# Second block: turns, index scores and the compressed-key turn placed inside the gate and feature projections

### What is the reference?

```python
def hybrid_layer(x, norm_w, w_in, w_out, ...):
    h = rmsnorm_2(x, norm_w)
    p = split_cols(h @ w_in)
    o_a = dsa_mixer(rope(p['a_q']), rope(p['a_k']), p['a_v'], rope(p['a_qi']), rope(p['a_ki']), p['a_wi'])
    o_b = nsa_mixer(rope(p['b_q']), p['b_kc'], p['b_vc'], rope(p['b_ks']), p['b_vs'], rope(p['b_kw']), p['b_vw'], p['b_g'], ...)
    o_c = shortconv_mixer(p['c_b'], p['c_c'], p['c_x'], conv_w)
    o_d = pool_mixer(p['d_u'], pool_w, pool_scale)
    mixed = concatenate([silu(p['a_gate']) * o_a, silu(p['b_gate']) * o_b,
                         silu(p['c_gate']) * o_c, silu(p['d_gate']) * o_d])
    return x + mixed @ w_out

def dsa_mixer(q, k, v, qi, ki, wi):            # for each block of 128 queries:
    logits = einsum('bqhd,bsd->bqhs', qi, ki) * IDX_DIM ** -0.5          # index scores, 8 heads
    score = einsum('bqhs,bqh->bqs', relu(logits), wi * IDX_HEADS ** -0.5)
    _, idx = top_k(where(causal, score, -inf), 128)
    # softmax attention of q over the chosen keys alone

def nsa_mixer(...):                            # attention over compressed, selected and window keys
    k_cmp = rope(compress(kc_tok, w_cmp_k))    # 31 blocks of 32 tokens
    v_cmp = compress(vc_tok, w_cmp_v)
    ...
```

### What was edited?

The turns of a are placed inside the projection ag (before chunks 2 and 6), the first block's index scores and the turns of b inside f0 (before chunks 1, 3, 5 and 7), the second block's scores inside bg, the third's inside f1, and the turn of the compressed keys inside f2 (before chunk 6). All of these now use the bank half that their host doesn't use. f0 moves ahead of bg, and ScalarE's order of emptying follows. As hosts alternate between the halves, pool and wo0 also change halves. No arithmetic is added or taken away. In `project(name, act, before)` a function given for chunk k runs ahead of the slab that starts with chunk k; a slab holds two chunks for ag and bg and one for f0, f1 and f2.

```diff
--- before.py
+++ after.py
@@ -1376,10 +1376,12 @@
         "h_t0": by_dve, "h_t1": by_dve,
         "za0": tok(w_in, 0, A_W // 2), "za1": tok(w_in, A_W // 2, A_W // 2),
         "zb0": tok(w_in, Z_B, B_W // 2), "zb1": tok(w_in, Z_B + B_W // 2, B_W // 2),
-        "a_t0": turned, "a_t1": turned, "ix10": turned, "ix11": turned,
-        "ag": feat(Z_AGATE, 256), "b_t0": turned, "b_t1": turned, "ix20": turned, "ix21": turned,
-        "bg": feat(Z_BGATE, 256), "cmp": turned, "f0": feat(Z_C), "ix30": turned, "ix31": turned,
-        "f1": feat(Z_C + W512), "f2": feat(Z_C + 2 * W512), "cmp_t": turned,
+        "a_t0": dict(turned, inside="ag"), "a_t1": dict(turned, inside="ag"), "ag": feat(Z_AGATE, 256),
+        "ix10": dict(turned, inside="f0"), "ix11": dict(turned, inside="f0"),
+        "b_t0": dict(turned, inside="f0"), "b_t1": dict(turned, inside="f0"), "f0": feat(Z_C),
+        "ix20": dict(turned, inside="bg"), "ix21": dict(turned, inside="bg"), "bg": feat(Z_BGATE, 256), "cmp": turned,
+        "ix30": dict(turned, inside="f1"), "ix31": dict(turned, inside="f1"), "f1": feat(Z_C + W512),
+        "cmp_t": dict(turned, inside="f2"), "f2": feat(Z_C + 2 * W512),
         "pool": by_dve, "wo0": wo(0), "wo1": wo(1),
     }
     L = Layer(nc, m, s, groups, layer)
@@ -1482,21 +1484,35 @@
                                      kit[32 * r:32 * r + 32, 0:(i + 1) * P], start=True, stop=True)
                 last.then_inc(s["banks_full"], 1)
 
-            pe.wait_ge(s["a_ready"], 1)
-            L.turn(pe, "a_t0", [(b, t * P, src) for t in range(TT) for b, src in enumerate(
-                (za[:, t, 0:P], za[:, t, P:2 * P], dup[:, 0, t, :], dup[:, 1, t, :]))])
-            L.turn(pe, "a_t1", [(b, t * P, za[:, t, A_QI + b * P:A_QI + (b + 1) * P]) for t in range(TT) for b in range(2)])
-            L.emptied(pe, "a_t1")
-            index_scores(1, 0)
-            index_scores(1, 1)
-            L.project(pe, "ag", ht)
-            pe.wait_ge(s["b_ready"], 1)
-            L.turn(pe, "b_t0", [(b, t * P, src) for t in range(TT) for b, src in enumerate(
-                (zb[:, t, 0:P], zb[:, t, P:2 * P], dup[:, 2, t, :], dup[:, 3, t, :]))])
-            L.turn(pe, "b_t1", [(0, t * P, zb[:, t, B_KC:B_KC + P]) for t in range(TT)])
-            index_scores(2, 0)
-            index_scores(2, 1)
-            L.project(pe, "bg", ht)
+            def turn_a(k):
+                pe.wait_ge(s["a_ready"], 1)
+                if k == 0:
+                    L.turn(pe, "a_t0", [(b, t * P, src) for t in range(TT) for b, src in enumerate(
+                        (za[:, t, 0:P], za[:, t, P:2 * P], dup[:, 0, t, :], dup[:, 1, t, :]))])
+                else:
+                    L.turn(pe, "a_t1", [(b, t * P, za[:, t, A_QI + b * P:A_QI + (b + 1) * P]) for t in range(TT) for b in range(2)])
+
+            def turn_b(k):
+                pe.wait_ge(s["b_ready"], 1)
+                if k == 0:
+                    L.turn(pe, "b_t0", [(b, t * P, src) for t in range(TT) for b, src in enumerate(
+                        (zb[:, t, 0:P], zb[:, t, P:2 * P], dup[:, 2, t, :], dup[:, 3, t, :]))])
+                else:
+                    L.turn(pe, "b_t1", [(0, t * P, zb[:, t, B_KC:B_KC + P]) for t in range(TT)])
+
+            def turn_cmp():
+                pe.wait_ge(s["cmp_ready"], 1)
+                L.begin(pe, "cmp_t")
+                t_.matmul(L.banks("cmp_t")[:, 0, 0:NCMP], kcmp[0:NCMP].rearrange("p a e -> p (a e)"), ident[0:NCMP, 0:NCMP],
+                          start=True, stop=True).then_inc(s["banks_full"], 1)
+
+            def first_index():
+                L.emptied(pe, "a_t1")
+                index_scores(1, 0)
+
+            L.project(pe, "ag", ht, {2: lambda: turn_a(0), 6: lambda: turn_a(1)})
+            L.project(pe, "f0", ht, {1: first_index, 3: lambda: index_scores(1, 1), 5: lambda: turn_b(0), 7: lambda: turn_b(1)})
+            L.project(pe, "bg", ht, {2: lambda: index_scores(2, 0), 6: lambda: index_scores(2, 1)})
             pe.wait_ge(s["blocks_ready"], 1)
             pe.wait_ge(s["small_loaded"], n_small)
             L.begin(pe, "cmp")
@@ -1505,15 +1521,8 @@
                     last = t_.matmul(L.banks("cmp")[0:NCMP, b, 0:HD2], blocks[r, j, :], wcmp[r, j, :],
                                      start=j == 0, stop=j == CLEN - 1)
             last.then_inc(s["banks_full"], 1)
-            L.project(pe, "f0", ht)
-            index_scores(3, 0)
-            index_scores(3, 1)
-            L.project(pe, "f1", ht)
-            L.project(pe, "f2", ht)
-            pe.wait_ge(s["cmp_ready"], 1)
-            L.begin(pe, "cmp_t")
-            t_.matmul(L.banks("cmp_t")[:, 0, 0:NCMP], kcmp[0:NCMP].rearrange("p a e -> p (a e)"), ident[0:NCMP, 0:NCMP],
-                      start=True, stop=True).then_inc(s["banks_full"], 1)
+            L.project(pe, "f1", ht, {1: lambda: index_scores(3, 0), 4: lambda: index_scores(3, 1)})
+            L.project(pe, "f2", ht, {6: turn_cmp})
             L.attend(pe, A, 0, U, finished=4)
             pe.wait_ge(s["pooled"], 1)
             L.begin(pe, "pool")
@@ -1566,23 +1575,23 @@
             empty("a_t0", [(qat, bank[:, 0:2, :], ACT.Copy, HD2 ** -0.5), (kat, bank[:, 2, :], ACT.Copy, 1.0), (kit, bank[:, 3, :], ACT.Copy, 1.0)])
             empty("a_t1", [(qit, L.banks("a_t1")[:, 0:2, :], ACT.Copy, 1.0)])
             a.activation(sg, zb[:, :, B_G:B_G + 12], ACT.Sigmoid).then_inc(s["gated"], 1)
+            empty("ag", [(fm[:, 0:2, :], L.banks("ag")[:, 0:2, :], ACT.Silu, 1.0)])
             relu_of(0)
             relu_of(1)
-            empty("ag", [(fm[:, 0:2, :], L.banks("ag")[:, 0:2, :], ACT.Silu, 1.0)])
             bank = L.banks("b_t0")
             empty("b_t0", [(qbt, bank[:, 0:2, :], ACT.Copy, HD2 ** -0.5), (kst, bank[:, 2, :], ACT.Copy, 1.0), (kwt, bank[:, 3, :], ACT.Copy, 1.0)])
             empty("b_t1", [(kcv, L.banks("b_t1")[:, 0, :], ACT.Copy, 1.0)])
+            empty("f0", [(fm[:, 4:8, :], L.banks("f0"), ACT.Copy, 1.0)])
             relu_of(2)
             relu_of(3)
             empty("bg", [(fm[:, 2:4, :], L.banks("bg")[:, 0:2, :], ACT.Silu, 1.0)])
             bank = L.banks("cmp")
             empty("cmp", [(kcmp[0:NCMP, 0, :], bank[0:NCMP, 0, 0:HD2], ACT.Copy, 1.0), (vcmp[0:NCMP, 0:HD2], bank[0:NCMP, 1, 0:HD2], ACT.Copy, 1.0), (vcmp[0:NCMP, HD2:], bank[0:NCMP, 1, 0:HD2], ACT.Copy, 1.0)])
-            empty("f0", [(fm[:, 4:8, :], L.banks("f0"), ACT.Copy, 1.0)])
             relu_of(4)
             relu_of(5)
             empty("f1", [(fm[:, 8:10, :], L.banks("f1")[:, 0:2, :], ACT.Copy, 1.0), (fm[:, 10:12, :], L.banks("f1")[:, 2:4, :], ACT.Silu, 1.0)])
+            empty("cmp_t", [(kcmpt, L.banks("cmp_t")[:, 0, 0:NCMP], ACT.Copy, 1.0)])
             empty("f2", [(fm[:, 12:14, :], L.banks("f2")[:, 0:2, :], ACT.Copy, 1.0), (fm[:, 14:16, :], L.banks("f2")[:, 2:4, :], ACT.Silu, 1.0)])
-            empty("cmp_t", [(kcmpt, L.banks("cmp_t")[:, 0, 0:NCMP], ACT.Copy, 1.0)])
             A.steps(0, U, (3, A.copy), (0, A.exp))
             L.square_right(act, 1, junk)
```

### Where does the old version spend its time?

The page is one execution under the profiler, slowest core; times in us unless marked ns, Lnnn a source line. Parts: engine busy times, 40 slices in busy tenths (PEclk is TensorE's granted clock), DMA queues, the critical chain, the costliest instruction groups (busy, mean ns, idle before and its releaser), DMA issues. The chain is left out here.

```text
span 2902.3 us, 38743 instructions
## 1 busy us (share of the span) xinstructions
PE 2706.6 (93%) x14204; PEld 2196.5 (76%) x14204; DVE 1076.0 (37%) x1936; ACT 758.2 (26%) x1469; POOL 1868.5 (64%) x1562
## 2 busy tenths in 40 slices
PE   6999999999999997999999999999998998989987
PEld 5788776877888886788777778888887875677755
DVE  4452555211210113344374310310112487526783
ACT  3331564100120201341465100120111214212251
POOL 5647223888898995748420888898886772366704
PEclk9999999999999998999999999999998997989988
DMA  4323101333233233323100233223234320142202
GB/s 122 102 56 83 33 8 27 87 94 92 91 98 95 94 98 77 113 66 82 46 8 9 82 92 98 88 95 98 95 97 84 89 79 28 33 86 76 80 1 73
DMA packets 159284, 214.77 MB, mean 74 GB/s; under 512 B 51696, under 2 KB 69360, under 8 KB 159088
## 3 DMA queue, kind: packets, MB, share of 16 engines
q1 hardware_dynamic: 120336, 207.27, 24.3%
q10 hardware_dynamic: 38752, 4.95, 1.4%
HBM read 210.06 MB, written 2.10 MB: 73 GB/s over the span
## 5 line engine op out<-in xcount | busy, mean ns | idle before, releaser
L293 POOL TENSOR_TENSOR weight_parts<-weight_ring,zero 128x512 fp32r<-128x512 f32 (+3 forms) x736 | 790.2, 1074 | 735.5 <-PE ps L376 368.4
L296 POOL TENSOR_TENSOR weight_parts<-weight_ring,weight_parts 128x512 fp32r<-128x512 f32 (+4 forms) x804 | 1062.6, 1322 | 129.4 <-ACT weight_parts L304 71.0
L378 PE MATMUL ps<-h_feature_major_high,weight_parts 128*128 128x512 f32 x2304 | 589.4, 395 | 17.9 <-POOL weight_parts L293 11.6
L378 PEld LDWEIGHTS ps<-h_feature_major_high,weight_parts 128*128 128x128 f32 x2304 | 431.3, 189 | 124.4 <-POOL weight_parts L293 19.4
L376 PE MATMUL ps<-weight_parts,h_feature_major_high 128*128 128x512 f32 (+3 forms) x1920 | 438.4, 368 | 18.7 <-POOL weight_parts L293 7.8
L376 PEld LDWEIGHTS ps<-weight_parts,h_feature_major_high 128*128 128x128 f32 x1920 | 341.7, 192 | 71.3 <-POOL weight_parts L293 8.2
L378 PE MATMUL ps<-h_feature_major_low,weight_parts 128*128 128x512 f32 x1152 | 311.5, 393 | 0.0
L376 PE MATMUL ps<-weight_parts,ut_high 128*128 128x512 f32 x1024 | 254.7, 390 | 0.0
L378 PEld LDWEIGHTS ps<-h_feature_major_low,weight_parts 128*128 128x128 f32 x1152 | 218.5, 190 | 46.5
L376 PE MATMUL ps<-weight_parts,h_feature_major_low 128*128 128x512 f32 (+3 forms) x960 | 231.6, 364 | 0.0
L524 PE MATMUL ps<-arena 64*128 64x512 f32 (+9 forms) x704 | 179.4, 509 | 49.6 <-ACT probs L619 29.4
(11 more groups left out here) (255 smaller groups left out, 2912.9 us busy)
## 6 DMA issues: line engine op xcount, KB each, us to landing
weight_ring<-in_w_in SPq DMA_DIRECT2D x272, 256.0 KB, 2.6
weight_ring<-in_w_mlp SPq DMA_DIRECT2D x256, 256.0 KB, 2.7
weight_ring<-in_w_out SPq DMA_DIRECT2D x64, 256.0 KB, 2.5
weight_ring<-in_w_mem_kv SPq DMA_DIRECT2D x32, 256.0 KB, 2.7
weight_ring<-in_w_diff_o SPq DMA_DIRECT2D x32, 256.0 KB, 2.7
weight_ring<-in_w_in SPq DMA_DIRECT2D x32, 170.0 KB, 2.4
weight_ring<-in_w_in SPq DMA_DIRECT2D x32, 168.0 KB, 2.2
weight_ring<-in_w_in SPq DMA_DIRECT2D x32, 163.0 KB, 2.2
```

Of the source, the lines that this page charges most:

```text
L293: self.nc.gpsimd.tensor_tensor(high, raw, self.m["zero"][:].broadcast_to([P, raw.shape[1]]), ALU.add).then_inc(self.s["slab_high"], 1)
L296: self.nc.gpsimd.tensor_tensor(low, raw, high.bitcast(F32), ALU.subtract).then_inc(self.s["slab_split"], 1)
L378: last = self.nc.tensor.matmul(banks[:, t, :], w[:, cut], h, **ends)
```

### How long did it take before?

| What | us |
|---|---|
| Time before, median of 3 runs (2900.97 to 2902.9) | 2902.8 |
| The profiled execution: time / span | 2904.73 / 2902.3 |
| Busy in the span: PE / POOL / DVE / ACT | 2706.6 / 1868.5 / 1076.0 / 758.2 |
| Second layer of the second block, 2297 to 2411 us (114 us): PE busy / DVE busy / POOL busy | 104.79 / 92.21 / 81.63 |
| The same stretch: PE waits for ACT to empty turns / index scores before it goes on (sum) | 3.8 + 0.9 / 2.9 |
| PE waits for ACT at the start of attention | 1.8 |
| First turn group to attention's first PE row | 2297.08 to 2411.14 |
| PE: index scores of block 1, both quads | 1.15 |
| ACT: two rectifications of 128x1024 / two of 128x1536 / two of 128x2048 | 1.92 / 2.80 / 3.65 |

### What happened to the run time?

The kernel now needs 0.65% more time.

The changed kernel took 2919.72 us (median of 4 runs, 2918.43 to 2921.34) against 2901.89 us before (median of 4 runs): a ratio of 1.0065, 95% interval 1.0052 to 1.0078. It is 17.8 us slower. The profiled execution took 2918.43 us, its span is 2916.5 us.

What follows compares the result with a forecast made beforehand. VectorE was to replace TensorE as the bound before attention: 4.7 us beyond its slack plus 4 beside GpSimd gave 8.7, less 2.15 at pooling, net 6.5 us a layer, 13 over two: 2915.5 us, range 2907.5 to 2921.5.

Steps and rivals of the forecast that it cites:

- The late scores: First choice's second quad on VectorE: behind four gate slabs, three of f0 and the a turns, it starts 13.9 us later.
- the later choices wait for nothing more: VectorE's top-k choices after the first: forecast to have no further wait for scores, so no further delay.
- The slack: VectorE before attention: its 9.23 us of slack is used up by the later scores, leaving 4.7 us of delay.
- GpSimd beside VectorE: VectorE's sums before attention: GpSimd's weight splits beside them cost, say, 4 us in all in each layer.
- seven sums at 0.6 us: VectorE's choices: some seven sums that ran alone each lose about 0.6 us beside GpSimd, say 4 in all.
- GpSimd now splits weights without a pause: Reason given for VectorE's dearer sums: 1242 ns for 384 elements against 485 for 256.
- What comes back behind attention: Pooling matmul behind attention: it changes bank half and no longer waits for the last close, giving back 2.15 us.
- TensorE's end: TensorE's last projection before attention: forecast to end near 2397.5 us instead of 2409.
- 2.7 us at the lower clock: TensorE behind its first two waits: about 2.7 us at the lower clock was to go with them.
- attention's wait of 1.78 us: TensorE at attention: this 1.78 us, part of its 9.4 us of waits in a layer, was to go.
- The sum: Whole kernel: attention 8.7 us later, less 2.15 us, net 6.5 us a layer, 13 over two layers; 2915.5 us.
- The way to the other side: Strongest faster case: scores as early as before, attention 9.2 us earlier, 2.15 us twice, 2880 us; faster had chance 0.05.
- The rival, TensorE's clock: From the experiments' theory B: TensorE's lower clock after its long idle time costs the time; no chance given.

### Why was the prediction right, and which of its terms were mis-sized?

**The main cause.** The change makes the kernel slower because VectorE ends this stretch after it, and no longer TensorE. VectorE makes three top-k choices here, about 95 us of work behind the second quad of index scores of the first choice. Before, it was done 9.23 us ahead of TensorE. With the turns and scores inside the projections that second quad started 24.6 us behind the last token-major projection instead of 10.2: 14.4 us late. VectorE's work from there grew from 95.3 to 103.2 us. 14.4 + 8.0 - 9.2 is 13.2, and attention's first maximum came 13.1 us later (127.8 us against 114.7). TensorE, which had been rid of its waits, stood idle for 23.08 us. With the turns of a and the scores of block 1 ahead of the first gate again, the turns of b inside that gate and the scores of block 2 inside the first feature projection, the first maximum came after 111.6 us and the kernel took 2888.64 us, 0.36% less than the kernel before, measured beside it; the change as made took 0.65% more. With the order of the change kept and GpSimd's splits narrowed to 8 columns, VectorE took 86.5 us instead of 103.2 and the kernel 2887.24 us. So both parts of the cause are shown, the late scores and the longer work.

**The late scores: right.** The prediction counted the slabs and turns that now stand ahead of the second quad and got a delay of 13.9 us; it was 14.4. That "the later choices wait for nothing more" held: the second block's scores were ready 5.4 us before VectorE took them. It does not hold in every order. With the turns of a and the first scores alone moved back to their early place, VectorE waited 15.19 and 3.40 us for the scores of the second block instead, its first maximum came after 127.9 us, and the kernel took 2922.15 us. Moving the first group of scores back alone gained nothing; moving the second one forward as well was worth 16.2 us a layer.

**The slack: right.** The 9.23 us were used up whole; the first maximum follows the last instruction of the third choice with no wait.

**GpSimd beside VectorE: right in kind, mis-sized.** The prediction put 4 us a layer on VectorE's sums being slowed by GpSimd's splits. It was 8.0. The step that failed is the count of what is slowed: seven sums at 0.6 us. Copies, the mask's addition, the scaling that writes the choice, and the rotation of the compressed keys pay as well. By stretches, after minus before: second quad of choice 1, +2.2; its copy and mask, +0.8; writing choice 1, +0.8; scores of choice 2 with copy and mask, -1.8; writing it, +0.2; rotating the compressed keys, +1.8; scores of choice 3 with copy and mask, +4.0. That is 8.0. With the splits narrowed to 8 columns the whole stretch fell from 103.2 to 86.5 us. So the splits cost VectorE 16.7 us after the change. If the same 182 instructions would need 86.5 us without full splits in the kernel before, too, which was not run, they cost 8.8 us there (95.3 less 86.5), and the difference is the growth that was measured.

The reason given, "GpSimd now splits weights without a pause", doesn't hold as it stands. The waits of GpSimd from 2294 to 2400 us (us in total, times, longest us), in the kernel before and then in the changed one, became more and shorter:

```profile
POOL weight_parts L293 <- PE ps L378: 28.8, 20, 9.6
```

```profile
POOL weight_parts L293 <- PE ps L378: 21.3, 26, 4.1
```

In the stretch from the second quad to the first maximum GpSimd was even busy for less, 63.00 us instead of 78.78, as after the change its last split ended 21.9 us before the first maximum; and still VectorE's busy time rose from 84.79 to 92.66 us. What counts is where GpSimd's pauses fall. The timeline of POOL in the kernel before shows three that mattered:

```profile
2310.10 1.09 POOL L293 TENSOR_TENSOR weight_parts<-weight_ring,zero 128x512 fp32r<-128x512 f32 x1 [9.62 <-PE ps L378]
...
2327.76 1.72 POOL L293 TENSOR_TENSOR weight_parts<-weight_ring,zero 128x512 fp32r<-128x512 f32 x1 [6.98 <-PE ps L378]
...
2368.37 1.59 POOL L293 TENSOR_TENSOR weight_parts<-weight_ring,zero 128x512 fp32r<-128x512 f32 x1 [4.37 <-PE ps L378]
```

TensorE's turns and waits held back the split buffers, so GpSimd stood still for 9.62 us until 2310.10, just while VectorE added up the first choice (2305.04 to 2309.77), for 6.98 us until 2327.76, when it wrote that choice (2327.40), and for 4.37 us until 2368.37, while it rotated the compressed keys and began the third choice (2365.19). The waits that the change took away had been quiet time for VectorE. Where the turns of a and the first scores stood ahead of the first gate again, GpSimd stood still for 9.58 us again, and VectorE went from the second quad to the copy behind it in 2.63 us, as in the kernel before; in the changed kernel it took 4.79 us. After the change GpSimd's longest pause is 4.1 us, and it falls on choice 2, whose sums did become cheaper (1242 to 857 ns).

The Trainium skill, "SBUF — State Buffer", section "Who interferes with whom", states that a VectorE instruction with two SBUF inputs contends with a GpSimd instruction that reads SBUF, and that copies and scalings in a two-port mode contend as well, while one with a single SBUF input outside those modes doesn't. The traces agree: the two-input sum of 512 elements takes 752 ns beside the narrowed splits and 1503 ns beside full ones, the copy of 128 elements 228 against 1004 ns, and the search for eight maxima over 256 elements takes 428 ns where GpSimd is busy for 11.79 of 17 us (2325 to 2342 us of the changed kernel) and 429 ns with the splits narrowed.

**What comes back behind attention: right in kind, a little small.** The prediction had 2.15 us a layer for the pooling product, which no longer waits for the last close. From the first maximum to wo0 the changed kernel took 3.75 us less in the first layer and 2.37 in the second. The traces of the four further kernels that were run, all with the exchanged halves, have 92.4 to 92.6 us there in the first layer and 91.0 to 92.4 in the second, 2.2 to 3.9 less than before; what makes them differ by 1.5 us was not looked for. Beyond it, with no wait just ahead, wo0's first four products take 1.16 us instead of 2.22, at a granted clock of 1.00 (2511 to 2518 us) instead of 0.76 (2504 to 2511 us in the kernel before). With the halves alone exchanged the layers were 3.5 and 4.1 us shorter in the trace, and the timed gain was 3.5 us in all (interval 0.3 to 6.7).

**TensorE's end: overstated, without effect.** The last projection was to end 11.5 us earlier. The terms named for it, 7.6 us of waits ahead of attention and 2.7 us at the lower clock, make 10.3. Measured from the end of zb, the last projection ended after 103.1 us, where it had ended after 111.9: 8.8 less. Part of what is missing is that a quad of the first block's scores inside a projection takes 0.71 us, where both together took 1.15. Nor did attention's wait of 1.78 us go as forecast: one of 1.54 us for ScalarE stood there after the change. As VectorE ends the stretch, all this made no difference.

**The sum.** 6.5 us a layer were forecast, 7.35 and 9.35 came; 2915.5 us forecast, 2919.72 measured, inside the range. The sum was 4 us a layer short on VectorE and, behind the first maximum, 3.6 us short on the gain in the first layer and 1.1 in the second (5.75 and 3.24 against 2.15). These two errors work against each other, so that it landed as near as it did is in part luck.

**The way to the other side: missed.** The prediction held that with the scores as early as before attention would start 9.2 us earlier and the kernel take 2880 us. With the scores of both blocks early, the first maximum came 3.1 us earlier than before the change (111.6 against 114.7) and the kernel took 2888.64 us. What that sum put at nothing is the growth of VectorE's work: from the second quad on it needed 101.4 us there instead of 95.3, 0.9 of it a wait for the third block's scores.

**The rival, TensorE's clock.** Behind its idle time of 23 us TensorE runs at the lower of its two levels: windows of the changed kernel, then of the kernel before (length us, busy us and instructions of PE, PEld, DVE, ACT, POOL, granted clock, DMA share, GB/s):

```profile
2423.00:2440.00 17.00, 16.46 (x80) 8.84 (x82) 13.33 (x47) 8.15 (x38) 0.00 (x0) 0.50 0.01 1
```

```profile
2412.00:2427.00 15.00, 14.24 (x78) 7.70 (x74) 11.39 (x45) 7.78 (x35) 0.00 (x0) 0.54 0.06 17
```

But attention started at the lower clock before, too, behind a wait of 1.8 us: 0.54 of full speed over 15 us against 0.50 (1.2 GHz) over 17. From the first maximum to wo0 the changed kernel took 91.0 and 92.6 us in the two layers; with the bank halves alone exchanged, and no long idle time ahead, it was 92.6 and 91.2. So no loss by the clock shows there.

### What carries over to other kernels?

Before filling an engine's waits, look at who waits for what stands behind them: work moved inside a longer group arrives later, and if it feeds an engine with less slack than the move is long, the bound changes hands. Place such feeders by their consumer's need: the first group of scores moved back alone gained nothing, and the best of the placements tried (first scores ahead of the first gate, second ones in the first feature projection) took 0.36% less than the kernel before. And a stall of one engine can be quiet time for another that shares a path with it; when the stall goes, count every instruction that it had sheltered.

### What did the runs show of the hardware?

- Beside GpSimd's full-width splits, VectorE's two-input sums of 512 elements took twice as long as beside splits of 8 columns (1503 against 752 ns). Some instructions with a single input lost even more of their own length: the copy of 128 elements took 1004 against 228 ns, the scaling of 256 elements to bfloat16 1092 against 295 ns. The searches for maxima and the replacements didn't change (428 and 429 ns, and 410 and 410 ns, over 256 elements).
- GpSimd pays too: in the kernel before, a split's first pass takes 1.04 us beside VectorE's searches and up to 1.72 us where it meets a VectorE instruction with two inputs.
- The pooling product's four matmuls took 3.31 us behind a wait of 2.15 us and 1.98 us without it.
